# Old x added on VectorE, the cache transposed ahead of the column sums, and one column sum for each latent

## The diff under test

Old x is added on VectorE in the first block; GpSimd has no addition there and issues the loads of the cache right after the last product, ahead of that of the rope table. The transposes of the cache stand ahead of the column sums of the block's end. The two splits of weights that stood ahead of the last square stand behind it on ScalarE and behind the reciprocal on VectorE. The squares of each latent are added on VectorE, and one column sum is taken of each.

```diff
 def fpost_act(act, f, p):
     y_square(act, f, p, KD // 2 - 1, 0)
     y_square(act, f, p, KD // 2 - 1, 1)
+    if p is fpost[0]:
+        split_hi_first(act)
+        cache_act(act)
     post_act(act, p)
...
 def fpost_dve(dve, f, e, gain, p=None):
     square_sum(dve, e, KD - 2)
     dve.wait_ge(*e["root"].at(1))
     nc.vector.reciprocal(INV[:], ROOT[:]).then_inc(e["inv"].sem, 1)
+    if p is not None:
+        split_lo(dve, MIX0)
+        split_lo(dve, MIX0 + 1)
+        cache_dve(dve)
     dve.wait_ge(*f["moved"].at(32))
     dve.wait_ge(*e["spread"].at(1))
     for k in range(KD):
         g = GROW[gain] + k
         nc.vector.scalar_tensor_tensor(out=X[:, k], in0=X[:, k], scalar=GCOLS[:, g:g + 1], in1=spread_at(POST_SPREAD),
                                        op0=ALU.mult, op1=ALU.mult).then_inc(e["t"].sem, 1)
-        if p is None and k % 2 == 0:
+        if p is not None and 0 < k < KD - 1:
+            low_dve(dve, p, k - 1)
+        if p is not None or k % 2 == 0:
             dve.wait_ge(*e["t"].at(k + 1))
-            nc.vector.tensor_tensor(X[:, k], X[:, k], XOLD[:, k], ALU.add).then_inc(e["x_dve"].sem, 1)
-        if p is not None and k >= 2:
-            low_dve(dve, p, k - 2)
+            nc.vector.tensor_tensor(X[:, k], X[:, k], XOLD[:, k], ALU.add).then_inc(e["x" if p is not None else "x_dve"].sem, 1)
     if p is not None:
         low_dve(dve, p, KD - 2)
         low_dve(dve, p, KD - 1)
...
 def fpost_pe(pe, p):
+    if p is fpost[0]:
+        cache_pe(pe)
     pe.wait_ge(*p["acc"].at(KD - 2))
     frame_sums(ACC[:], POST_SUM, True, False)
...
+def cache_act(act):      # moved from the head of mix1_act
+    act.wait_ge(m1["cache_T"], 1)
+    nc.scalar.activation(C_HI[:, :, T:TK], PS[:, 6, :].rearrange("p (k t) -> p k t", k=KC), ACT.Copy).then_inc(m1["cache_hi"], 1)
+    nc.scalar.activation(KR[:, T:TK], PS[0:ROPE, 7, 0:PAST], ACT.Copy).then_inc(m1["kr_c"], 1)
+
+def cache_dve(dve):      # moved from the head of mix1_dve
+    dve.wait_ge(m1["cache_hi"], 1)
+    nc.vector.tensor_tensor(C_LO[:, :, T:TK], PS[:, 6, :]..., C_HI[:, :, T:TK].bitcast(F32), ALU.subtract).then_inc(m1["cache_lo"], 1)
...
-def mix1_pe(pe):
+def cache_pe(pe):        # the head of mix1_pe
     pe.wait_ge(cache_in, 32)
     for k in range(KC):
         for t in range(2):
             nc.tensor.transpose(PS[:, 6, ...], CIN[:, t, k * P:(k + 1) * P], IDENT[:])
     for t in range(2):
         last = nc.tensor.transpose(PS[0:ROPE, 7, t * P:(t + 1) * P], KIN[:, t, :], IDENT[:])
     last.then_inc(m1["cache_T"], 1)
...
     tile(B_CKV + 1, 0).then_inc(w_used, 1)
-    for i in range(KQ):
-        pe.wait_ge(m1["sq"], i + 1)
-        last = frame_sums((PAIR[:, 0], PAIR[:, 1], ACC[:])[i], 2, i == 0, i == KQ - 1)
-    last.then_inc(m1["aq_sum"], 1)
+    pe.wait_ge(m1["sq_added"], KQ - 1)
+    frame_sums(ACC[:], 2, True, True).then_inc(m1["aq_sum"], 1)
...
-    for i in range(KC):
-        pe.wait_ge(m1["sq"], KQ + i + 1)
-        last = frame_sums(TF[:, i], 6, i == 0, i == KC - 1)
-    last.then_inc(m1["c_sum"], 1)
+    pe.wait_ge(m1["sq_added"], KQ)
+    frame_sums(TF[:, 0], 6, True, True).then_inc(m1["c_sum"], 1)
...
 def mix1_dve(dve):       # in the loop over the tiles of both latents
         if i:
             split_lo(dve, B_AQ + i + 2)
+        if i == KQ:
+            dve.wait_ge(m1["sq"], KQ)
+            for j in range(2):
+                if j:
+                    dve.wait_ge(m1["sq_added"], 1)
+                nc.vector.tensor_tensor(ACC[:], ACC[:], PAIR[:, j], ALU.add).then_inc(m1["sq_added"], 1)
+    dve.wait_ge(m1["sq"], KQ + KC)
+    nc.vector.tensor_tensor(TF[:, 0], TF[:, 0], TF[:, 1], ALU.add).then_inc(m1["sq_added"], 1)
     inverse("aq_root", "aq_inv")
...
 def cache_pool(pool):
     pool.wait_ge(*ff[0]["used"].at(MIX0))
     pool.wait_ge(*ff[0]["u_lo"].at(2 * NP))
-    pool.dma_start(TRIG[:], rope_table).then_inc(g_in, 16)
     pool.dma_start(CIN[:], ...).then_inc(cache_in, 16)
     pool.dma_start(KIN[:], ...).then_inc(cache_in, 16)
+    pool.dma_start(TRIG[:], rope_table).then_inc(g_in, 16)
...
 # the queues
-    fpost_pool(pool, ff[0], fpost[0])     # GpSimd
     cache_pool(pool)
...
-    split_hi_first(act)                   # ScalarE
     fpost_act(act, ff[0], fpost[0])
...
-    split_lo(dve, MIX0)                   # VectorE
-    split_lo(dve, MIX0 + 1)
     fpost_dve(dve, ff[0], fpost[0], "ff1_post_g", pre)
```

More of the change, by code:

```diff
@@ L1123, in fpost_pool @@
             pool.wait_ge(*f["moved"].at(32))
-            for k in range(1, KD, 2) if e is fpost[1] else range(KD):
+            for k in range(1, KD, 2):
                 pool.wait_ge(*e["t"].at(k + 1))
@@ L1134, in fpost_pe @@
             spread(POST_SPREAD).then_inc(p["spread"].sem, 1)
+        def cache_act(act):
+            act.wait_ge(m1["cache_T"], 1)
+            nc.scalar.activation(C_HI[:, :, T:TK], PS[:, 6, :].rearrange("p (k t) -> p k t", k=KC),
+                                 ACT.Copy).then_inc(m1["cache_hi"], 1)
+            nc.scalar.activation(KR[:, T:TK], PS[0:ROPE, 7, 0:PAST], ACT.Copy).then_inc(m1["kr_c"], 1)
+        def cache_dve(dve):
+            dve.wait_ge(m1["cache_hi"], 1)
+            nc.vector.tensor_tensor(C_LO[:, :, T:TK], PS[:, 6, :].rearrange("p (k t) -> p k t", k=KC),
+                                    C_HI[:, :, T:TK].bitcast(F32), ALU.subtract).then_inc(m1["cache_lo"], 1)
         def split_hi_first(act):
@@ L1303, in build @@
         o = names("out", "T", "copied")
-        m1 = names("m1", "cache_T", "cache_hi", "cache_lo", "kr_c", "proj", "sq", "aq_sum", "aq_root", "aq_inv", "aq_spread",
+        m1 = names("m1", "cache_T", "cache_hi", "cache_lo", "kr_c", "proj", "sq", "sq_added", "aq_sum", "aq_root", "aq_inv", "aq_spread",
                    "cq", "c_sum", "c_root", "c_inv", "c_spread", "c", "cq_lo", "c_lo", "lf1", "soft", "lf", "mm", "em",
@@ L1381, in mix1_pe @@
             last.then_inc(m1["cache_T"], 1)
+        def mix1_pe(pe):
             def tile(b, bank, m=P, first=False, at_half=None):
@@ L1521, in mix1_act @@
         def mix1_act(act):
[L1522 to L1525, removed]
             pre_root_act(act, pre)
@@ L1590, in mix1_dve @@
         def mix1_dve(dve):
-            dve.wait_ge(m1["cache_hi"], 1)
-            nc.vector.tensor_tensor(C_LO[:, :, T:TK], PS[:, 6, :].rearrange("p (k t) -> p k t", k=KC),
-                                    C_HI[:, :, T:TK].bitcast(F32), ALU.subtract).then_inc(m1["cache_lo"], 1)
             pre_dve(dve, pre)
```

## What the kernel has to compute

```python
def rms_norm(x, g):
    y = x * lax.rsqrt(jnp.mean(x * x, axis=-1, keepdims=True) + EPS)
    return y * g

def swiglu_half(x, pre_g, w_gate, w_up, w_down, post_g):
    h = rms_norm(x, pre_g)
    u = jax.nn.silu(h @ w_gate) * (h @ w_up)
    return x + 0.5 * rms_norm(u @ w_down, post_g)

def run_layer(x, pos, token_mix, ff1, mix, ff2):
    x = swiglu_half(x, *ff1)
    h = rms_norm(x, mix_pre_g)
    proj = h @ w_in                     # aq (384), akv (256), ar (32), gates, heads ...
    q = rms_norm(aq, q_a_g) @ w_uq      # latent of the queries
    c_kv = rms_norm(akv, kv_a_g)        # latent of keys and values
    c_all = concatenate([cache_kv_latent, c_kv])   # running stream: 256 cached rows
    ...
    x = x + rms_norm(merged @ w_out, mix_post_g)
    return swiglu_half(x, *ff2)
```

## The kernel as it stood

| what | us |
|---|---|
| time, median of 3 (1279.97 to 1283.01) | 1281.98 |
| the profiled execution's own time | 1280.49 |
| its span | 1278.8 |
| TensorE busy (share of the span) | 1190.0 (93%) |
| VectorE busy | 925.6 (72%) |
| ScalarE busy | 635.5 (50%) |
| GpSimd busy | 118.6 (9%) |

### Its profile

How to read it: one execution, slowest core, us unless ns; L and a number is a source line. 1 busy time by engine, 2 the same in 40 slices (tenths; PEclk the granted TensorE clock), 3 DMA queues, 4 the chain that set the end, 5 groups by cost and what they waited for, 6 DMA issues and landing times.

```text
span 1278.8 us, 22012 instructions
## 1 busy us (share of the span) xinstructions
PE 1190.0 (93%) x8414; PEld 1132.4 (89%) x8414; DVE 925.6 (72%) x1388; ACT 635.5 (50%) x1248; POOL 118.6 (9%) x140
## 2 busy tenths in 40 slices
PE   6999999999988399999998999989999999999895
PEld 6999999999988399999976679969999999999894
DVE  7988998999888423644347562259889998999884
ACT  5566555655555223132256442335665555655552
POOL 2000000000000501524025001110000000000001
PEclk8999999999999599999999899959999999999996
DMA  7214324224316012332300101232143233233222
GB/s 248 80 55 132 91 75 123 76 76 124 92 50 186 28 34 66 81 76 80 86 11 14 37 1 34 66 107 67 50 116 100 75 112 100 61 117 99 75 99 75
DMA packets 164325, 104.72 MB, mean 82 GB/s; under 512 B 16955, under 2 KB 162704, under 8 KB 163712
## 3 DMA queue, kind: packets, MB, share of 16 engines
q1 hardware_dynamic: 163120, 101.50, 27.4%
q0 software_dynamic: 1088, 1.84, 0.5%
q10 hardware_dynamic: 16, 0.00, 0.0%
HBM read 95.06 MB, written 8.27 MB: 81 GB/s over the span
## 4 chain that ended last, share of the span: by engine, by line
PE 78%; DVE 11%; issue 4%; ACT 4%; DMA 2%; POOL 1%; SPq 0%; POOLq 0%; DVEq 0%; ACTq 0%
PE PS L627 43%; PE PS L391 17%; PE PS L669 4%; PE PS L409 4%; ACT WQ_HI L719 2%; PE PS L2128 2%; PE PS L2099 2%; DVE SB L766 1%; POOL X L1126 1%; PE PS L423 1%; PE PS L2114 1%; DVE TU L845 1%; DVE SB L770 1%; DVE UF L1017 1%; DMA RAWP<-in_ff_w_up 1%
## 5 line engine op out<-in xcount | busy, mean ns | idle before, releaser
L627 PE MATMUL PS<-HHI,WQ_HI 128*128 128x288 f32 x1120 | 332.3, 297 | 8.0 <-ACT SNQ L701 3.9
L627 PE MATMUL PS<-HLO,WQ_HI 128*128 128x288 f32 x1120 | 330.4, 295 | 0.0
L627 PE MATMUL PS<-HHI,WQ_LO 128*128 128x288 f32 x1120 | 329.4, 294 | 0.0
L627 PEld LDWEIGHTS PS<-HHI,WQ_HI 128*128 128x128 f32 x1120 | 209.9, 187 | 10.9 <-ACT WQ_HI L719 6.6
L719 ACT ACTIVATE WQ_HI<-SB 128x512 fp32r<-128x512 f32 (+2 forms) x288 | 163.8, 570 | 99.6 <-PE PS L627 57.0
L627 PEld LDWEIGHTS PS<-HHI,WQ_LO 128*128 128x128 f32 x1120 | 210.9, 188 | 0.0
L627 PEld LDWEIGHTS PS<-HLO,WQ_HI 128*128 128x128 f32 x1120 | 210.3, 188 | 0.0
L627 PE MATMUL PS<-UHI,WQ_HI 128*128 128x288 f32 x616 | 185.1, 300 | 11.6 <-DVE ULO L832 9.4
L627 PE MATMUL PS<-ULO,WQ_HI 128*128 128x288 f32 x616 | 183.1, 297 | 0.0
L627 PE MATMUL PS<-UHI,WQ_LO 128*128 128x288 f32 x616 | 183.0, 297 | 0.0
L719 ACT ACTIVATE WQ_HI<-RAWP 128x512 fp32r<-128x512 f32 (+2 forms) x216 | 121.7, 563 | 41.7 <-PE PS L627 32.2
(11 more groups left out here) (379 smaller groups left out, 2242.5 us busy)
## 6 DMA issues: line engine op xcount, KB each, us to landing
RAWP<-in_ff_w_gate SPq DMA_DIRECT2D x44, 512.0 KB, 4.0
RAWP<-in_ff_w_up SPq DMA_DIRECT2D x44, 512.0 KB, 5.3
RAWP<-in_ff_w_down SPq DMA_DIRECT2D x24, 768.0 KB, 4.4
RAW<-in_w_in SPq DMA_DIRECT2D x21, 512.0 KB, 3.8
x_spill<-X SPq DMA_DIRECT2D x2, 2304.0 KB, 9.1
XOLD<-x_spill SPq DMA_DIRECT2D x2, 2304.0 KB, 9.7
RAWP<-in_ff_w_down SPq DMA_DIRECT2D x8, 512.0 KB, 3.4
RAW<-in_w_out SPq DMA_DIRECT2D x8, 512.0 KB, 4.0
```

The costliest lines, as they stand in the source:

```text
L627: last = nc.tensor.matmul(PS[:, bank, 0:HT], w, h, start=i in (P1, P7, P2) and k == 0 and s == 0, stop=k == n - 1 and s == 2, skip_group_c ...
```

## Measured

| what | before | after |
|---|---|---|
| median | 1282.49 us (1279.97 to 1283.99, 4 runs) | 1261.84 us (1259.86 to 1263.54, 4 runs) |
| the profiled execution's own time | 1280.49 us | 1259.86 us |
| its span | 1278.8 us | 1258.1 us |

What follows compares the result with a forecast made beforehand. It took TensorE's queue at the first block's joint with the mixer to be held by cache transposes awaiting transfers behind GpSimd's additions; 15.9 us there plus 4.1 us of latent sums made 20 us: 1262 us, range 1256 to 1270.

Steps and rivals of the forecast that it cites:

- The first tile starts only when the cache has landed: Joint of first feed-forward block and mixer: transfers land near 411 instead of 440.96 us, tile ends near 446: 15.9 us won.
- slow for seven microseconds: First mixer tile: TensorE starts at 424.4 us, needs nearly twice its full-clock step time for some seven microseconds, ends near 446.
- Its rival, in which TensorE is slow through the whole first tile: First mixer tile: eight steps of 4.1 us end at 457, leaving 8 us of gain and 1274 us; no chance given.
- One VectorE step of about 2.35 us: First mixer tile: factor (0.76), addition about the same, low part (0.82); h arrives from 424.4 to about 440 us.
- Moving the additions to VectorE: First mixer tile: the addition of old x, about 0.76 us, counted in the VectorE step the first product waits for.
- The column sums of the block's end start no earlier: End of first block: sums freed of two splits (2.35 us) but behind the transposes still start near 412 us.
- the splits cost 0.3 us of the wait for the spread: End of first block: the two moved splits fill the wait for the spread and cost perhaps 0.3 us.
- Three of five groups of latent sums go: After the first tile: three groups of column sums leave a gapless TensorE at 1.36 us each, 4.1 us won.

## Looking back

### Why the prediction was right

The prediction said 1262 us; 1261.84 was measured. The main cause of the gain is that the two cache transfers no longer wait in GpSimd's queue behind its eight additions of old x, so that TensorE, whose queue has the transposes of the cache ahead of the first mixer tile, no longer stands 20.2 us waiting for the second of them, as it did in the kernel before:

```profile
441.00 1.12 PE L1378 MATMUL PS<-IDENT,CIN 128*128 128x128 f32 x4 [20.17 <-DMA KIN<-in_cache_k_rope]
```

With nothing but the three loads put ahead of the additions, GpSimd still adding, the kernel took 1269.24 us and the first tile ended 16.2 us sooner after the first factor, VectorE's scaling of the first tile of y (24.66 us against 40.87); with the additions on VectorE but the loads held until the last of them, it took 1287.46 us in its one run, and TensorE waited 22.7 us again. The mechanism was right; that the number came within 0.2 us is luck, since the runs alone scatter by 3.7 us and terms that were off by 0.6 to 1.9 us cancelled. The prediction gave 0.95 to "faster" without a size: a gain of 2% it neither forecast (1.6%) nor got (1.7%).

Point by point:

- *The first tile starts only when the cache has landed, and would then wait for VectorE instead.* Right. The prediction put the first product 3.1 us after the first factor and the tile's end 24.7 us after it; measured were 3.4 us (424.38 after 420.97) and 25.3 us (446.28). The end fits in part by luck. The prediction started TensorE at 424.4 and let it run slow for seven microseconds, with 4.1 us a step at half clock and 2.14 at full; eight such steps end at 445, not at its 446. No row that it cites shows the seven: in the kernel before, TensorE ran slow for 6 us from the transposes on (441 to 447). In the changed kernel the clock stayed at half until about 433 us, 8.7 us after the first product, and TensorE waited another 0.56 us for VectorE. Its rival, in which TensorE is slow through the whole first tile, was summed up a little low too: eight steps of 4.1 us from 424.4 leave 8.7 us of gain, not 8.
- *One VectorE step of about 2.35 us, no limit to TensorE after the first steps.* Right: 2.33 us for the factor, the addition and the low part of one tile. TensorE needs 0.81 + 1.34 us a step at full clock, and in this tile it ran slow at first, as forecast: the second product took 1.78 us and the group of column sums behind it 2.41.
- *Moving the additions to VectorE was part of the path.* The prediction counted VectorE's additions in the step that limits the first product, without asking whether they were needed. They are not: GpSimd's pace of 1.89 us a tile would have served as well (24.66 us with GpSimd adding, 25.91 with VectorE). The difference of 1.25 us is not a price of the additions that these runs establish, since TensorE's clock came back sooner in the one run (mean 0.74 over 432 to 434 us, 9 us after its first factor) than in the other (0.57 over 436 to 438, 12 us after).
- *The column sums of the block's end start no earlier, now behind the transposes, and the splits cost 0.3 us of the wait for the spread.* The start was right: 6.1 us after the addition at which the chain leaves the down-projection (406.04 us before, 407.62 after), in both kernels. It was made up of other terms than forecast: taking the two splits away from VectorE brought its last addition of squares forward by 1.4 us, not by their 2.35, since it then waited 0.80 us for ScalarE's squares; and the transposes, which could start only when the cache had landed at 412.37 us, took the 1.4 us back. So nothing shows that the earlier place of the transposes brings time, unless by way of the clock. The size of the other term was wrong: the stretch up to the first factor became 1.6 us shorter instead of 0.3 longer. The 20 matmuls of sums took 3.84 us, not the 5.26 of before, and the spread 1.52 us, not 2.69, because the clock came back to full within the sums (granted 0.50 from about 413 to 416 us, then 1.00 to about 423). The splits and the low part of the cache then took up some 1.2 us of the 2.6 that this gave: the spread was done at 419.8 us, and VectorE came free at 421.06.
- *Three of five groups of latent sums go, 4.1 us.* Right: 4.11 us in the changed kernel, and 4.10 with this part alone (1278.36 us).

So the stages that the change touches gained 17.1 + 4.1 = 21.2 us where 15.9 + 4.1 = 20.0 was forecast. The 1.2 us more do not show in the time by themselves: the two profiles differ by 1.6 us the other way before the change acts and by 1.0 us this way after it, in code that is the same.

Whether the clock came back within the block's column sums because the transposes now run ahead of them, or by the moment at which they fell, was not tried; nor was the place of the splits by itself, nor the order of the three loads. Nobody ran the two edits that by these runs suffice, the loads ahead of GpSimd's additions and the latents' sums, as one kernel.

The windows that show the clock at the joint, before (us, busy time and count of TensorE, its weight loads, VectorE, ScalarE, GpSimd, then the granted clock, DMA share, GB/s):

```profile
412.00:418.00 6.00, 5.25 (x20) 4.22 (x20) 0.22 (x2) 0.41 (x2) 0.00 (x0) 0.50 0.60 104
...
424.00:430.00 6.00, 0.00 (x0) 0.00 (x0) 5.83 (x7) 4.76 (x8) 6.00 (x4) 0.50 0.00 0
...
442.00:448.00 6.00, 6.00 (x30) 5.54 (x29) 0.00 (x0) 0.45 (x1) 0.00 (x0) 0.58 0.01 3
```

and after:

```profile
412.00:418.00 6.00, 5.14 (x26) 4.25 (x26) 0.32 (x1) 3.14 (x7) 0.00 (x0) 0.72 0.32 96
...
424.00:430.00 6.00, 5.07 (x19) 4.38 (x20) 5.75 (x9) 3.10 (x5) 0.00 (x0) 0.50 0.09 5
430.00:436.00 6.00, 6.00 (x36) 5.39 (x36) 5.64 (x9) 3.65 (x6) 0.00 (x0) 0.74 0.00 0
436.00:442.00 6.00, 6.00 (x46) 5.36 (x46) 3.59 (x5) 2.70 (x4) 0.00 (x0) 1.00 0.00 0
```

Before, TensorE stands idle from 424 to 430 us while VectorE and GpSimd are busy nearly throughout, at half clock (0.50, the 1.2 GHz level), and starts the tile slow at 442. After, the slow start falls in the time in which h still arrives, and from about 433 us on it runs at full clock. It is not free there: the last low part of h was done at 439.75 us, so a TensorE at full clock throughout would have ended the tile near 443 us instead of 446.28 (an estimate: one product of 0.82 us and the last two groups of sums, 2.71, behind it).

### What to carry to other kernels

When TensorE waits for a transfer, look first at what stands ahead of its issue in the queue of the engine that issues it: an engine that is 9% busy can still send a load 27 us late. Where a change does two things that each free the same wait, cross them before you credit either; here two exchanged lines give the 16 us that the moved additions seemed to bring. Column sums on a TensorE without gaps are worth their full 1.36 us each if the additions that replace them lie under other tiles.

### What the runs showed of the hardware

- The clock's return varies between two executions of code that is the same. Just ahead of the change both kernels start the last down-projection after a 4.7 us wait of TensorE; in 372.5 to 378 us the granted clock averaged 0.74 before and 0.50 after, in the next 6 us 1.00 and 0.95, which is most of the 1.6 us by which the kernel after was late there. The Trainium skill (TensorE: Matmul & The Clock Gate, section on the HAM clock gate) says that the gate knows two rates, half and full, and that the number of slow matmuls differs from run to run; these traces agree, with 0.50 and 1.00 and means between them only where a window spans the change.
- VectorE's low part of h took 0.82 us with GpSimd idle and 1.23 to 1.26 us in the steps in which GpSimd added beside it (1.14 in the first, 1.65 to 1.67 in the last); GpSimd's additions took 1.4 us beside VectorE's first factors and 1.9 us beside the low parts. So a VectorE that does the additions too needs only 2.33 us a step, against 1.89 with two engines that slow each other. The factor, whose second operand lies in PSUM, took 0.80 to 0.81 us either way. The Trainium skill (SBUF — State Buffer, section "SBUF: two separate sides") says that a VectorE instruction with two inputs in SBUF and a GpSimd instruction that reads SBUF exclude each other on a shared pair of ports; the traces agree in which VectorE instruction grew, while the growth, 0.32 to 0.85 us, is less than one of GpSimd's additions.
